# Attention scores as three products of query and key halves, the two heads alternating on PE's row halves

**Profile.** How to read it: one execution, slowest core, us unless ns; L and a number is a source line. 1 busy time by engine, 2 the same in 40 slices (tenths; PEclk the granted TensorE clock), 3 DMA queues, 4 the chain that set the end, 5 groups by cost and what they waited for, 6 DMA issues and landing times.

```text
span 1126.1 us, 19254 instructions
## 1 busy us (share of the span) xinstructions
PE 1105.6 (98%) x6858; PEld 970.8 (86%) x6858; DVE 871.0 (77%) x1064; ACT 720.6 (64%) x978; POOL 53.7 (5%) x29
## 2 busy tenths in 40 slices
PE   7999999999999999999999999999999999999996
PEld 6989999989999998989989988878888888888884
DVE  6975885864554457766885868999999999999996
ACT  6376664464444446356665457888888888887884
POOL 0300000000000000200000000101010101101010
PEclk9999999999999999999999998999999999999998
DMA  9955445565555657755445469999999999999951
GB/s 307 248 167 156 141 146 186 179 194 184 186 174 161 222 186 211 207 160 176 134 140 182 159 229 399 371 379 347 362 362 354 382 336 391 339 389 334 389 210 40
DMA packets 139500, 276.47 MB, mean 246 GB/s; under 512 B 26608, under 2 KB 26928, under 8 KB 139440
## 3 DMA queue, kind: packets, MB, share of 16 engines
q1 hardware_dynamic: 136976, 267.20, 70.1%
q0 software_dynamic: 2304, 8.39, 2.0%
q10 hardware_dynamic: 160, 0.07, 0.0%
HBM read 273.52 MB, written 2.10 MB: 245 GB/s over the span
## 4 chain that ended last, share of the span: by engine, by line
PE 88%; DVE 6%; ACT 4%; issue 1%; DMA 0%; DVEq 0%; ACTq 0%
PE ps L1443 27%; PE ps L1445 27%; PE ps L1444 27%; PE ps L1611 1%; DVE w_lo L900 1%; ACT w_hi L514 1%; PE ps L1764 1%; PE ps L1835 1%; PE ps L1639 1%; DVE yl L900 1%; PE ps L1585 1%; ACT p_t L695 1%; PE ps L1750 1%; PE ps L1650 1%; PE ps L1529 1%
## 5 line engine op out<-in xcount | busy, mean ns | idle before, releaser
L900 DVE TENSOR_TENSOR w_lo<-raw,w_hi 128x1024 fp32r<-128x1024 f32 x268 | 326.1, 1233 | 154.3 <-ACT w_hi L514 152.1
L514 ACT ACTIVATE w_hi<-raw 128x1024 fp32r<-128x1024 f32 x268 | 281.4, 1059 | 180.3 <-PE ps L1445 177.6
L1443 PE MATMUL ps<-xh,w_hi 128*128 128x256 f32 x960 | 274.5, 286 | 0.0
L1444 PE MATMUL ps<-xl,w_hi 128*128 128x256 f32 x960 | 271.6, 283 | 0.0
L1445 PE MATMUL ps<-xh,w_lo 128*128 128x256 f32 x960 | 271.6, 283 | 0.0
L1443 PEld LDWEIGHTS ps<-xh,w_hi 128*128 128x128 f32 x960 | 184.1, 192 | 2.6 <-issue 2.1
L1444 PEld LDWEIGHTS ps<-xl,w_hi 128*128 128x128 f32 x960 | 184.1, 192 | 0.4
L1445 PEld LDWEIGHTS ps<-xh,w_lo 128*128 128x128 f32 x960 | 184.0, 192 | 0.0
L1443 PE MATMUL ps<-w_hi,xh 128*128 128x512 f32 x432 | 172.0, 398 | 1.1 <-DVE xl L927 0.8
L1444 PE MATMUL ps<-w_lo,xh 128*128 128x512 f32 x432 | 169.2, 392 | 0.0
L1445 PE MATMUL ps<-w_hi,xl 128*128 128x512 f32 x432 | 169.1, 392 | 0.0
(11 more groups left out here) (229 smaller groups left out, 1591.1 us busy)
## 6 DMA issues: line engine op xcount, KB each, us to landing
mix<-in_moe_w_gu_dram SPq DMA_DIRECT2D x112, 512.0 KB, 7.6
raw<-in_w_in_dram SPq DMA_DIRECT2D x96, 512.0 KB, 4.3
raw<-in_moe_w_gu_dram SPq DMA_DIRECT2D x80, 512.0 KB, 5.8
mix<-in_moe_w_down_dram SPq DMA_DIRECT2D x80, 512.0 KB, 5.5
raw<-in_ffn_w_gu_dram SPq DMA_DIRECT2D x48, 512.0 KB, 4.0
raw<-in_w_branch_dram SPq DMA_DIRECT2D x24, 512.0 KB, 3.6
raw<-in_ffn_w_down_dram SPq DMA_DIRECT2D x24, 512.0 KB, 4.7
raw<-in_w_out_dram SPq DMA_DIRECT2D x16, 512.0 KB, 3.5
```

The source lines that it names most:

```text
L514: act.activation(halves(u)[0], src, ACT.Copy).then_inc(hi_done, 1)
L900: dve.tensor_tensor(w_l, place(u)[0], w_h.bitcast(F32), ALU.subtract).then_inc(lo_done, 1)
L1443: mm(dst, ah, bh, start=first, stop=False, skip_group_check=True)
L1444: mm(dst, ah, bl, start=False, stop=False, skip_group_check=True)
```

**Starting point.**

| what | value |
|---|---|
| time of the profiled execution | 1127.95 us |
| its span | 1126.1 us |
| PE busy | 1105.6 us, 98% |
| VectorE / ScalarE / GpSimd busy | 871.0 (77%) / 720.6 (64%) / 53.7 us (5%) |
| chain that ended last: PE / VectorE / ScalarE | 88% / 6% / 4% |
| Fourier products of 128 rows and 256 columns (L1585), 16 in both layers | 7.2 us |
| PE's wait for the low half of an attention output (L1639 on L1120) | 1.4 us, in 2 places |
| GpSimd adding the mask to the bias tables (L471), 8 times | 16.8 us |
| VectorE taking 128x256 from PSUM with the high half subtracted (L1120) | 0.42 us each |

**Computes.**

```python
proj = xn @ w_in + b_in
q, k, v, u_f, u_x, u_g, gates = jnp.split(proj, SPLITS, axis=-1)
y_a = neighbourhood_attention(q, k, v, rpb, rows)
y_b = fourier_mix(u_f)
y_c = recurrent_branch(u_x, u_g, conv_w, conv_b, wa, ba, wx, bx, lam)
...
# neighbourhood_attention, one grid row of queries
scores = jnp.einsum('bhcd,bhicjd->bhcij', q_row, k_win) * scale + bias[None]   # scale = 64 ** -0.5
p = softmax(scores over the window)
return jnp.einsum('bhcij,bhicjd->bhcd', p, v_win)
```

**Change tried.** Queries and keys are stored as fp32r high and low halves, in parts of `yh` and `yl`. The scores become high·high, high·low and low·high, each for head 0 and then for head 1, accumulated in two PSUM banks. ScalarE writes two of the four high parts of a group; VectorE writes the other two, waits for ScalarE, and writes all four low parts. The scale 1/8 moves into the exponential, and GpSimd multiplies the bias tables by 8. Since the third branch's output shares a buffer with the key halves, the GELU steps of that branch come four steps later, and its halves wait until the scores are done.

```diff
-AT_F1, AT_F2, AT_LF, AT_LB, AT_GELU, AT_ATT = 8, 12, 16, 25, 34, 28
+AT_F1, AT_F2, AT_LF, AT_LB, AT_GELU, AT_ATT = 8, 12, 16, 25, 38, 28
...
+        q_h, q_l, k_h, k_l = yh[:, 0:BC, :], yl[:, 0:BC, :], yh[:, 2 * BC:3 * BC, :], yl[:, 2 * BC:3 * BC, :]
...
+                pool.tensor_scalar(bias_t[:, n * hp:n * hp + n, :], bias_t[:, n * hp:n * hp + n, :], 1 / SCALE, None,
+                                   ALU.mult).then_inc(bias_scaled, 1)
+                pool.wait_ge(bias_scaled, 4 * l + hp + 1)
                 pool.tensor_tensor(... mask ...)
...
-                        if g == Q:
+                        if g in (Q, K):
                             for m in range(2):
-                                i = act.activation(q_t[:, m, :], ps[:, b0, SEQ * m:SEQ * m + SEQ], ACT.Identity,
-                                                   scale=SCALE, bias=col2[:, O_BQ + 4 * l + m:O_BQ + 4 * l + m + 1])
+                                i = act.activation({Q: q_h, K: k_h}[g][:, m, :], ps[:, b0, SEQ * m:SEQ * m + SEQ],
+                                                   ACT.Identity, bias=col[:, bc + m:bc + m + 1])
...
                     if k == AT_GELU + 5:
                         act.wait_ge(yc_ok, l + 1)
+                        act.wait_ge(s_ps, NA * (l + 1))
...
+                        elif g in (Q, K):
+                            hi_t, lo_t = {Q: (q_h, q_l), K: (k_h, k_l)}[g]
+                            for m in range(2, 4):
+                                i = dve.tensor_scalar(hi_t[:, m, :], ps[:, b0 + 1, SEQ * (m - 2):SEQ * (m - 2) + SEQ],
+                                                      col[:, bc + m:bc + m + 1], None, ALU.add)
+                            i.then_inc(qk_h, 1)
+                            dve.wait_ge(qk_h, 2 * l + GROUPS[:n + 1].count(Q) + GROUPS[:n + 1].count(K))
+                            dve.wait_ge(evac_a, evacs(ACT_EVACS, l, n))
+                            for m in (2, 3, 0, 1):
+                                i = dve.scalar_tensor_tensor(
+                                    out=lo_t[:, m, :], in0=ps[:, b0 + m // 2, SEQ * (m % 2):SEQ * (m % 2) + SEQ],
+                                    scalar=col[:, bc + m:bc + m + 1], in1=hi_t[:, m, :].bitcast(F32),
+                                    op0=ALU.add, op1=ALU.subtract)
+                            i.then_inc(evac_d, 1)
...
                     if k == AT_GELU + 7:
                         dve.wait_ge(yc_h, l + 1)
+                        dve.wait_ge(s_ps, NA * (l + 1))
...
-                        for hh in range(2):
-                            q = slice(HD * hh, HD * hh + HD)
-                            ins = mm(ps[:, 4 + hh, 0:SEQ], q_t[q, hp, P * t:P * t + P], k_t[q, hp, :],
-                                     start=True, stop=True)
+                        for n, (a, b) in enumerate(((q_h, k_h), (q_h, k_l), (q_l, k_h))):
+                            for hh in range(2):
+                                q = slice(HD * hh, HD * hh + HD)
+                                ins = mm(ps[:, 4 + hh, 0:SEQ], a[q, hp, P * t:P * t + P], b[q, hp, :],
+                                         start=(n == 0), stop=(n == 2))
                         ins.then_inc(s_ps, 1)
```

More of the change, by code:

```diff
@@ L154, in build @@
         bias_t = mix[:, 0:N_BIAS].rearrange("p (s c) -> p s c", c=GRID_W)
-        q_t, k_t, v_t, uf_t, ug_t, conv_t = (mix[:, N_BIAS + W * i:N_BIAS + W * i + W] for i in range(6))
-        q_t, k_t, conv_t = (a.rearrange("p (c s) -> p c s", c=BC) for a in (q_t, k_t, conv_t))
+        v_t, uf_t, ug_t, conv_t = (mix[:, N_BIAS + W * i:N_BIAS + W * i + W] for i in range(2, 6))
+        conv_t = conv_t.rearrange("p (c s) -> p c s", c=BC)
+        q_h, q_l, k_h, k_l = yh[:, 0:BC, :], yl[:, 0:BC, :], yh[:, 2 * BC:3 * BC, :], yl[:, 2 * BC:3 * BC, :]
         v_t = v_t.rearrange("p (t n) -> p t n", t=TT)
@@ L238, in build @@
         vec_t, col_ok, lam_act, col2_ok, zeroed = sem("vec_t"), sem("col_ok"), sem("lam_act"), sem("col2_ok"), sem("zeroed")
-        eps_ok, bias_ok = sem("eps_ok"), sem("bias_ok")
+        eps_ok, bias_scaled, bias_ok = sem("eps_ok"), sem("bias_scaled"), sem("bias_ok")
         h_ready, squares, rms_ok, normed = sem("h_ready"), sem("squares"), sem("rms_ok"), sem("normed")
         xt_ps, xh_ok, xl_ok, acc_first = sem("xt_ps"), sem("xh_ok"), sem("xl_ok"), sem("acc_first")
-        evac_a, evac_d = sem("evac_a"), sem("evac_d")
+        evac_a, evac_d, qk_h = sem("evac_a"), sem("evac_d"), sem("qk_h")
         f1_ps, ut_a, ut_d, f2_ps, yb_full, yb_h, yb_l = sem("f1_ps"), sem("ut_a"), sem("ut_d"), sem("f2_ps"), sem("yb_full"), sem("yb_h"), sem("yb_l")
@@ L614, in mixer @@
                         bc = l * NB + 4 * g
-                        if g == Q:
+                        if g in (Q, K):
                             for m in range(2):
-                                i = act.activation(q_t[:, m, :], ps[:, b0, SEQ * m:SEQ * m + SEQ], ACT.Identity,
-                                                   scale=SCALE, bias=col2[:, O_BQ + 4 * l + m:O_BQ + 4 * l + m + 1])
-                        elif g in (K, UX, UG):
+                                i = act.activation({Q: q_h, K: k_h}[g][:, m, :], ps[:, b0, SEQ * m:SEQ * m + SEQ],
+                                                   ACT.Identity, bias=col[:, bc + m:bc + m + 1])
+                        elif g in (UX, UG):
                             for m in range(2):
-                                dst = {K: k_t[:, m, :], UX: ux_t[:, m, 2:2 + SEQ],
+                                dst = {UX: ux_t[:, m, 2:2 + SEQ],
                                        UG: ug_t[:, SEQ * m:SEQ * m + SEQ]}[g]
@@ L694, in mixer @@
                         for hh in range(2):
-                            ins = act.activation(p_t[:, j % 2, hh, :], p_t[:, j % 2, hh, :], ACT.Exp,
+                            ins = act.activation(p_t[:, j % 2, hh, :], p_t[:, j % 2, hh, :], ACT.Exp, scale=SCALE,
                                                  bias=nmax[:, j % 2, hh:hh + 1], accum_out=rsum[:, j % 2, hh:hh + 1])
@@ L971, in set_up_columns @@
                 for l in range(2):
-                    dve.tensor_scalar(col2[:, O_BQ + 4 * l:O_BQ + 4 * l + 4], col[:, l * NB + 4 * Q:l * NB + 4 * Q + 4],
-                                      SCALE, None, ALU.mult)
                     dve.tensor_scalar(col2[:, O_GB + 24 * l:O_GB + 24 * l + 24],
@@ L1033, in mixer @@
                                 src = ps[:, b0 + 1, SEQ * (m - 2):SEQ * (m - 2) + SEQ]
[L1034 to L1042, removed]
+                                dst = {UX: ux_t[:, m, 2:2 + SEQ],
+                                       UG: ug_t[:, SEQ * m:SEQ * m + SEQ]}[g]
+                                if g == UX and l == 0:
+                                    dve.wait_ge(zeroed, 1)
+                                i = dve.tensor_scalar(dst, src, col[:, bc + m:bc + m + 1], None, ALU.add)
                             i.then_inc(evac_d, 1)
@@ L1107, in mixer @@
                         link(dve.tensor_reduce(smax[:, b2, :], p_t[:, b2, :, :], AX_X, ALU.max))
-                        dve.tensor_scalar(nmax[:, b2, :], smax[:, b2, :], -1.0, None, ALU.mult).then_inc(s_max, 1)
+                        dve.tensor_scalar(nmax[:, b2, :], smax[:, b2, :], -SCALE, None, ALU.mult).then_inc(s_max, 1)
                     if 1 <= j < NA + 1:
```

**Effect.** New time over old: 1.0021, so close to no change.

The changed kernel takes 1130.84 us (median, 1129.60 to 1132.88), the kernel before, in the same runs, 1128.48 us (1127.68 to 1129.81). The ratio is 1.0021, 95% interval 1.0013 to 1.0028: slower by about 2.4 us.

The account below looks back on a forecast made before the run. PE was taken to bound the kernel nearly throughout. From 1128.0 us, 5.0 off for the scores and first units and 2.6 added for PE's waits on VectorE gave 1125.6 us, range 1122.5 to 1129.5.

Parts of the forecast that it names:

- The scores fall from 0.63 to 0.36 us per unit, about 5 us in all: Attention scores on PE: three slots of 0.12 us replace 0.63 us, 0.27 us less per unit, part of about 5 us.
- The first units of a layer also lose a change of type, 0.2 us each: First two attention units of a layer, followed by no other float32 product: some 0.2 us less each.
- The alternation of the heads makes them overlap: Score products on PE: alternating heads on row halves work side by side, so six take about three slots, 0.36 us.
- The way to slower that the prediction named: Scores: six weight loads prevent overlap, 0.72 us or more; query wait stays; 1132 us; slower overall given 0.14.
- GpSimd has time for the scaling: Bias table scaling on GpSimd: claimed to fit in its free time, with no cost entered in the sum.
- The low parts push unit 15 back and PE waits 1.1 to 1.3 us in each layer, 2.6 us in all: Mixer, query group: VectorE's four low parts delay unit 15's low half by 1.7 us; PE waits, 2.6 us in two layers.
- The GELU steps come out even: Later GELU steps free VectorE before early attention's 0.7 us wait but load it before the next such wait: counted as nothing.

**Why the prediction was wrong.**

The forecast was 1125.6 us, a gain of 2.4 us; measured was 1130.84 us, a loss of 2.4 us. The main cause of the loss is a stall of TensorE in the mixer of layer 0, in front of weight unit 15: 4.70 us, of which about 3.1 us is waiting for VectorE and 1.5 us the following unit at a lower granted clock. VectorE came late for two reasons that add up: GpSimd's new multiplication of the bias tables held it back by some 2 us (the query group began at 55.03 us instead of 52.86, and at 53.16 with the multiplication taken out), and the query's new low parts took 1.66 us more, against a slack of some 0.7 us. With the multiplication alone taken off GpSimd the kernel took 1127.8 us, with the low parts alone moved behind unit 15 1128.0 us, and with both 1125.8 us, about 2.9 us under the kernel before, with no stall at that place.

Point by point:

- *The scores fall from 0.63 to 0.36 us per unit, about 5 us in all.* This step failed most in size. The scores fell from 0.63 to 0.55 us, and from one unit to the next PE needed 7.47 instead of 7.56 us: 1.3 to 1.5 us in 16 units. The three slots of 0.12 us were right, but the step also holds about 0.2 us that does not belong to products: its first and its last start-to-start distance are 0.22 and 0.21 us instead of 0.12. The forecast compared the 0.63 us, which contain this cost, with three bare slots. And it did not ask whether the old scores ran side by side already. They did, by these numbers: a float32 product over all rows takes 0.45 us (7.2 us for 16), and 0.63 less 0.2 us is just that for both heads. The 0.2 us come both ways: the Trainium skill, TensorEngine Tiling (Array Packing), section "Key Properties", says that changing the tiling mode drains TensorE, and that tiles operate independently; the gaps at both ends of the step, with six products in the time of three between them, agree with both. A like distance stands behind a mere idle stretch (0.22 us after the wait of 2.97 us), so an emptied TensorE is enough for it.
- *The first units of a layer also lose a change of type, 0.2 us each.* They don't. Where the scores stand between weight products, PE took 0.21 us to enter the step and 0.22 us for the first distance behind it, with plain float32 scores as with fp32r ones. There the number type makes no difference to the cost of going into products of 64 rows and out again.
- *The alternation of the heads makes them overlap.* They overlap, but not by the alternation: with all three products of one head issued before the other's the step took 0.56 us. The way to slower that the prediction named, weight loads that keep the halves from overlapping (1132 us), is not what happened either, though its time lies close to the measured one.
- *GpSimd has time for the scaling.* Its own time was free, VectorE's was not. This step put the scaling at nothing, was wrong and decided the sign. The scaling delayed GpSimd's mask passes, and VectorE, which waits such a pass out, met them with its low halves of the weights: two took 2.8 us. With the scaling taken off GpSimd they took 1.22 us again and the kernel was 3.06 us faster.
- *The low parts push unit 15 back and PE waits 1.1 to 1.3 us in each layer, 2.6 us in all.* Right place, right mechanism, and about the right size by itself: with the scaling gone layer 0's wait was 1.25 us. But layer 1 lost only 0.19 us. There GpSimd's passes end at 478 us, before VectorE reaches this stretch; in the kernel before it came to the query group at 481.98 us, with PE's unit 12 at 482.31, against 52.86 and 51.69 us in layer 0, so it had about 1.5 us more slack. Taking layer 0's slack for layer 1 too was wrong.
- *The clock.* I did not reckon with it. The granted clock stayed at 1.00 after the waits of 1.25 and 1.92 us, and in one profile after 2.70 us; after 2.97 us in the changed kernel it averaged 0.62 over the next unit, which cost 1.5 us.
- *The GELU steps come out even.* They don't: moving them four steps later, alone, in the kernel before, took away PE's wait of 0.7 us for an attention output in each layer and made it 1.43 us faster. This gain, which was not forecast, hides part of the other misses.

The sum as measured in the traces: 4.7 + 0.2 for the stalls, less about 1.4 for the scores, less 1.5 for the attention waits: 2.0 us, which is the offset of the two traces from the router on.

**What to carry to other kernels.**

An engine that is idle is not free if its passes hold up another one: before moving work to GpSimd, look at what VectorE runs at that moment and how much slack its next consumer has, and also at where GpSimd's own later passes then fall. Delays on one engine add up, and what exceeds the slack is paid: here 3.9 us met a slack of 0.7 us, and taking away the one or the other made the kernel 3.1 or 2.8 us faster. A step's price read from the trace holds the cost of entering and leaving it; before forecasting its replacement, take that part out of both.

**What the runs showed of the hardware that was not expected.**

- Products on the two row halves of PE ran side by side although the program issued all of one head's first (0.56 us for six products of 256 columns, records in pairs). Interleaving the heads in the program was not needed here.
- VectorE operations that began 0.1 us behind a mask pass of GpSimd (1.85 us, two tensors added) took 2.8 us instead of 1.22: the pass was waited out, not shared. A scaling pass (2.13 us, one tensor times a constant) was not waited out: a low half that began 0.37 us behind one took 1.54 us and ended before it.
- After one wait of 2.97 us the weight products came 0.21 us apart instead of 0.12 us, at the lower clock level, for most of the following unit; after waits of 1.25, 1.92 and 2.70 us in other profiles they kept their pace.
